# Context columns of seven key and value tiles computed right behind the feed-forward part

**Trace summary.** One profiled execution on the slowest core, in us unless ns is written; L12 is line 12 of the kernel. 1 busy time (PEld: TensorE's weight loads), 2 busy tenths in 40 slices (PEclk: granted clock), 3 DMA queues, 4 the chain that ended last, 5 costly groups with the idle time before them and its releaser, 6 DMA issues. The chain is left out here.

```text
span 3459.5 us, 59413 instructions
## 1 busy us (share of the span) xinstructions
PE 3237.1 (94%) x24436; PEld 3021.6 (87%) x24452; DVE 1679.3 (49%) x2815; ACT 1338.9 (39%) x2369; POOL 479.2 (14%) x471
## 2 busy tenths in 40 slices
PE   6999999999899899997989888999998899889998
PEld 5999987787678899996889878999997789879997
DVE  3666643547734456664435673222227536643234
ACT  3222322347623332234337663212125547542324
POOL 1110010036400010011013201001010104110100
PEclk9999999999999999998999999999999999989999
DMA  4444422111022234541101321111123112412222
GB/s 141 165 163 169 145 80 74 53 64 38 26 85 98 96 130 171 176 172 59 56 18 39 123 99 50 62 62 62 62 69 109 64 36 51 144 58 95 86 95 89
DMA packets 90715, 314.07 MB, mean 91 GB/s; under 512 B 10128, under 2 KB 14480, under 8 KB 90320
## 3 DMA queue, kind: packets, MB, share of 16 engines
q1 hardware_dynamic: 86736, 296.06, 25.4%
q0 software_dynamic: 3280, 13.68, 1.2%
q10 hardware_dynamic: 432, 0.52, 0.0%
HBM read 302.62 MB, written 2.10 MB: 88 GB/s over the span
## 5 line engine op out<-in xcount | busy, mean ns | idle before, releaser
L2292 DVE TENSOR_TENSOR r_Wbasel<-r_Wf,r_Wbaseh 128x1024 fp32r<-128x1024 f32 (+1 forms) x292 | 363.6, 1246 | 546.5 <-ACT r_Wbaseh L1677 546.2
L1677 ACT ACTIVATE r_Wbaseh<-r_Wf 128x1024 fp32r<-128x1024 f32 (+1 forms) x292 | 301.7, 1037 | 466.2 <-PE PS L1095 358.3
L1093 PE MATMUL PS<-r_X2h,r_Wbaseh 128*128 128x256 f32 (+1 forms) x1336 | 410.5, 307 | 30.6 <-DVE r_X2l L2505 16.1
L1093 PE MATMUL PS<-r_X1h,r_Wbaseh 128*128 128x264 f32 (+2 forms) x1216 | 391.2, 322 | 17.6 <-DVE r_Wbasel L2292 11.4
L1095 PE MATMUL PS<-r_X2h,r_Wbasel 128*128 128x256 f32 (+1 forms) x1336 | 402.5, 301 | 0.0
L1094 PE MATMUL PS<-r_X2l,r_Wbaseh 128*128 128x256 f32 (+1 forms) x1336 | 400.4, 300 | 0.0
L1094 PE MATMUL PS<-r_X1l,r_Wbaseh 128*128 128x264 f32 (+2 forms) x1216 | 378.8, 311 | 0.0
L1095 PE MATMUL PS<-r_X1h,r_Wbasel 128*128 128x264 f32 (+2 forms) x1216 | 378.2, 311 | 0.0
L2292 DVE TENSOR_TENSOR r_Wtopl<-r_Wf,r_Wtoph 128x1024 fp32r<-128x1024 f32 (+1 forms) x165 | 197.3, 1197 | 285.1 <-ACT r_Wtoph L1677 285.0
L1093 PEld LDWEIGHTS PS<-r_X2h,r_Wbaseh 128*128 128x128 f32 x1336 | 256.2, 192 | 45.6 <-ACT r_XC L1851 9.5
L1094 PEld LDWEIGHTS PS<-r_X2l,r_Wbaseh 128*128 128x128 f32 x1336 | 258.6, 194 | 11.1 <-issue 2.6
(11 more groups left out here) (412 smaller groups left out, 8848.8 us busy)
## 6 DMA issues: line engine op xcount, KB each, us to landing
r_Wf<-in_wmod SPq DMA_DIRECT2D x96, 512.0 KB, 3.6
r_Wf<-in_f_in SPq DMA_DIRECT2D x88, 512.0 KB, 4.4
r_Wf<-in_g_in SPq DMA_DIRECT2D x88, 512.0 KB, 3.5
r_Wf<-in_g_out SPq DMA_DIRECT2D x56, 448.0 KB, 3.3
r_Wf<-in_w_o SPq DMA_DIRECT2D x40, 512.0 KB, 4.5
r_Wf<-in_f_out SPq DMA_DIRECT2D x32, 448.0 KB, 4.2
r_Wf<-in_f_out SPq DMA_DIRECT2D x16, 512.0 KB, 4.4
r_Wf<-in_g_out SPq DMA_DIRECT2D x16, 512.0 KB, 3.5
```

The source lines that it names most:

```text
L1093: self.e.matmul(o, wh, xh, start=first, stop=False)
L1677: e.activation(p.w(i, cols)[0], p.Wf[:, i % NW, 0:cols], ACT.Copy).then_inc(*p.hi.did(i))
L2292: e.tensor_tensor(l, p.Wf[:, i % NW, 0:cols], h.bitcast(F32), ALU.subtract).then_inc(*p.lo.did(i))
```

**Timings so far.**

| | before |
|---|---|
| median of 3 runs | 3466.53 us (3465.51 to 3469.93) |
| profiled execution | 3461.35 us, span 3459.5 us |
| TensorE matmul busy | 3237.1 us, 94% of the span |
| TensorE weight load busy | 3021.6 us, 87% |
| VectorE busy | 1679.3 us, 49% |
| ScalarE busy | 1338.9 us, 39% |
| GpSimd busy | 479.2 us, 14% |
| mean granted TensorE clock | 0.972 |
| DMA | 314.07 MB, mean 91 GB/s |

**Task.**

```python
for l in range(DEPTH_2):
    need_ctx_out = l < DEPTH_2 - 1
    ...
    h = modulate(x, sh1, sc1)
    hc = modulate(ctx, sh1x, sc1x)
    y, yc = mixing_sublayer(h, hc, ...)
...
def mixing_sublayer(h, hc, w_in, ...):
    qa, ka, va, zb, qc, kc, vc = split_cols(h @ w_in, IN_SIZES_2)
    qa_x, ka_x, va_x, zb_x, qc_x, kc_x, vc_x = split_cols(hc @ w_in, IN_SIZES_2)
    ...
```

**Change tried.** In each layer, the context columns of seven tiles (KA steps 6, 8, 9 and the four value tiles) become items at the head of `projection_items`, each with a weight tile of its own, with up to three weight tiles split ahead. In `projections` the same seven tiles are loaded again and multiplied with the latent columns alone. VT has four buffers in place of three. VectorE copies the context values into VT when they are made, and the waits for a free VT buffer are gone. The norm's waits of the first tile of a chunk are taken by whichever item comes first (`entered`).

```diff
-        self.VT, _ = at("VT", [128, 3, 768], F32, p)
+        self.VT, _ = at("VT", [128, 4, 768], F32, p)
...
+def own_chunks(l, s):
+
+    chs = qk_item(l, s)[3] if s < 10 else QS[0]
+    return chs[:1] if s in (6, 8, 9) or s >= 10 else chs
...
 def projection_items(l, gate):
-    items = []
+    items = [(("ahead", 3), 0, None)] + [(("qk", l, s, True, True, 0), 2.8, gate(0)) for s in (6, 8, 9)]
+    items += [(("vc", l, m), 2.8, gate(0)) for m in range(4)]
     heads = head_items(l)
...
+    items.append((("ahead", AHEAD), 0, None))
...
+        elif what == "vc":
+            l, m = a
+            N = p.norms[f"a{l}"]
+            self.tile_item("w2_v", (l, m), 8, p.X2, 16, N.chunks[0], ("v", l, m, 1), (p.dve, ("v", l, m, 1)), True, True,
+                           self.entered(N, 0))
...
-                self.lin(f"w2_{nm}", (l, m), 8, p.X2, 16, chs, ("qk", l, s), lambda c: (p.act, ("qk", l, s, c)))
+                self.lin(f"w2_{nm}", (l, m), 8, p.X2, 16, own_chunks(l, s), ("qk", l, s), lambda c: (p.act, ("qk", l, s, c)))
...
-                self.lin("w2_v", (l, m), 8, p.X2, 16, QS[0], ("v", l, m),
-                         lambda c: (p.dve if c else p.act, ("v", l, m, c)))
+                self.lin("w2_v", (l, m), 8, p.X2, 16, own_chunks(l, s), ("v", l, m),
+                         lambda c: (p.act, ("v", l, m, c)))
...
-                if m == 3:
-                    e.wait_ge(*p.mm.of(("vt", l, 0)))
-                e.activation(by_columns(p.VT[:, m % 3, 0:512]), by_rows(p.psb(p.bank(("v", l, m, 0)))),
+                e.activation(by_columns(p.VT[:, m, 0:512]), by_rows(p.psb(p.bank(("v", l, m, 0)))),
                              ACT.Copy).then_inc(*p.act.did(("v", l, m, 0)))
...
+        elif what == "vc":
+            l, m = a
+            self.begin_tile("w2_v", a, 1024, True)
+            e.wait_ge(*p.mm.of(("v", l, m, 1)))
+            e.tensor_copy(p.VT[:, m, 512:768], p.psb(p.bank(("v", l, m, 1)), 256)).then_inc(*p.dve.did(("v", l, m, 1)))
+            self.end_tile("w2_v", a, True)
...
-            if 10 <= s < 14:
-                m = s - 10
-                e.wait_ge(*p.mm.of(("v", l, m, 1)))
-                if m == 3:
-                    e.wait_ge(*p.mm.of(("vt", l, 0)))
-                e.tensor_copy(p.VT[:, m % 3, 512:768], p.psb(p.bank(("v", l, m, 1)), 256)).then_inc(
-                    *p.dve.did(("v", l, m, 1)))
```

More of the change, by code:

```diff
@@ L1059, in begin @@
         self.empty, self.held, self.closed, self.events = self.p.slot_numbers("base"), {}, set(), {}
-        self.parts, self.turn = {}, {}
+        self.parts, self.turn, self.inside = {}, {}, set()
     def take(self, key, *freed, n=1, part=None):
@@ L1253, in step, with entered @@
             self.tile_item(f"w2_{nm}", (l, m), 8, p.X2, 16, N.chunks[c], ("qk3", l, s, c),
-                           (p.act, ("qk3", l, s, c)), first, last,
-                           (lambda k: N.out(c, k)) if s == 0 or (l == 1 and s == 2) else None)
+                           (p.act, ("qk3", l, s, c)), first, last, self.entered(N, c))
+        elif what == "vc":
[3 more added lines that the diff above has]
+                           self.entered(N, 0))
         elif what == "tick":
             self.tick(*a)
+    def entered(self, N, c):
+        if (N.id, c) in self.inside:
+            return None
+        self.inside.add((N.id, c))
+        return lambda k: N.out(c, k)
     def output_item(self, l, m, c, ks):
@@ L1626, in value_turn @@
         for j, (a, z) in enumerate(VALUE_TILES if m < 3 else PLAIN_TILES):
-            t = e.transpose(p.psb2(b, 128 * j, 128 * j + 128, z - a), p.VT[:, m % 3, a:z], p.IDF)
+            t = e.transpose(p.psb2(b, 128 * j, 128 * j + 128, z - a), p.VT[:, m, a:z], p.IDF)
         t.then_inc(*p.mm.did(("vt", l, m)))
@@ L1775, in step @@
             self.end_tile(f"w2_{nm}", (l, m), last)
+        elif what == "vc":
+            self.lin("w2_v", a)
         elif what == "tick":
@@ L2123, in projections @@
             if s < 10:
-                for c, (c0, n) in enumerate(chs):
+                for c, (c0, n) in enumerate(own_chunks(l, s)):
                     e.wait_ge(*p.mm.of(("qk", l, s, c)))
```

**Forecast.** TensorE was taken to bound the kernel, with idle gaps around the norms. Fill 9 + 15, clock +3 and splits -3 gave 24 us saved, so 3442 us, range 3428 to 3457 us.

**Effect.** The edit hardly moved the run time (-0.29%).

The changed kernel takes 3456.57 us, the median of 9 runs (3451.67 to 3460.77). The kernel before takes 3466.53 us beside it, the median of 9 runs (3460.08 to 3469.93). The ratio is 0.9971, with a 95% interval from 0.9961 to 0.9981: 10 us faster, 6.6 to 13.5 us by the interval. 24 us were forecast.

The account below looks back on a forecast made before the run.

Parts of the forecast that it names:

- That TensorE has gaps there, and that ready matmuls can fill them: Around both layers' norms TensorE idles 15.2 + 22.8 = 38.0 us; about 20 us of ready matmuls per layer moves there.
- The fill, put at 9 us in layer 0 and 15 us in layer 1: Seven context tiles per layer, moved ahead of the latent tiles, save 9 us in layer 0 and 15 us in layer 1.
- the chain that the forecast named: Steps of the latent tokens' norm, whose waits end TensorE's idle time; X2l waits are 5.5 us and 7.8 us.
- The granted clock, put at +3 us: Around the norms the granted clock is 0.88 and 0.83; a fuller TensorE holds more of it, saving 3 us.
- The splits, put at -3 us: Splitting 14 added weight tiles adds 9 us of VectorE work per layer; it fits but delays the norm chain, costing 3 us.
- The way to slower that was named: Splits and copies queued ahead of norm steps cancel the fill; shorter tiles then wait for head norms: 3476 us; slower 0.05.
- The projections behind: Right behind the norms, the projections are full of matmuls; work taken out of them comes off the end.

**Why the saving was forecast at more than twice its size.**

Some of the numbers below are lengths of a layer's stretch in the traces, from its norms to the transpositions behind its attention. In layer 0 it takes 364.7 us in the kernels with the old order there (the mean of three) and 360.2 us in those with the order of the change; in layer 1 it takes 359.97 us before and 356.29 us with the change.

**Main cause of the measured outcome.** The kernel became 10 us faster (ratio 0.9971, 0.9961 to 0.9981), since the context columns of seven tiles in each layer (the fill), whose data were ready, went into time in which TensorE waited for the norm of the latent tokens. It became no faster than that since the weight tiles loaded anew for them must be split by ScalarE and VectorE, in the same in-order queues that compute that norm. In layer 1 the norm of the last chunk then ends 13.8 us later. With the seven tiles sharing one weight tile, so that 12 of the 14 added tiles with their loads and splits are gone and all the added matmuls stay, the kernel was about 21 us faster than before (ratio 0.994, 0.9919 to 0.9962). So the splits took back about half of what the fill is worth. The loads, which that kernel also leaves out, are not the cause as far as the traces show: no wait in these stretches of the changed kernel is ended by a DMA.

**That TensorE has gaps there, and that ready matmuls can fill them: right.** It was idle 15.2 us in layer 0 and 22.8 us in layer 1. In layer 0 the 5.5 us wait for the normalised latent tokens is gone in the changed kernel, and in layer 1 the waits for partial sums inside the norm fell from 6.6 to 0.6 us. With the change in layer 1 alone the kernel was 6.6 us faster (ratio 0.9981, 0.9971 to 0.9991). Layer 0's stretch is 4.5 us shorter with the change, layer 1's 3.7 us. A tile of the fill was put at 2.9 us, and it is that at full clock (24 matmuls, 120 ns apart).

**The fill, put at 9 us in layer 0 and 15 us in layer 1: too high.** With 12 of the 14 splits taken away, layer 0's stretch was 7.7 us shorter (364.7 - 357.05) and layer 1's was 11.0 us shorter (359.97 - 348.98), 18.7 us in all, the clock included. Fill and clock together were put at 27 us. The forecast said that some gaps would not take the fill, but allowed too little for them. In that kernel a wait of 5.6 us for a partial sum of the norm in layer 0 (4.7 us before) and one of 5.0 us for the last residual in layer 1 (3.9 us before) stand, each with a context tile ready right behind the step that waits. TensorE takes its matmuls in the fixed order, and the order has the norm's step first. In layer 0, 3.1 us more are waits for the squares of the head norms, which are no part of the chain that the forecast named and stayed as they were.

**The granted clock, put at +3 us: it gave nothing.** From 1590 to 1720 us and from 2660 to 2720 us the kernel before lost 0.12 x 70 + 0.17 x 60 = 18.6 us to a clock under full speed, counted as one minus the granted clock times the stretch. The changed kernel lost 0.08 x 64 + 0.16 x 73 + 0.06 x 60 = 20.4 us in the stretches that answer to them. Over the whole stretches of both layers it is 30.8 us before and 31.5 us with the change, which in single executions is no difference. Gaps of 5 to 10 us remained, and behind a gap the matmuls of the fill run at the low level as well: the added tile right behind the 5.0 us wait in layer 1 took 5.2 us, where one at full clock takes 3.0 us.

**The splits, put at -3 us: this is the step that failed most.** The forecast read VectorE as busy 38.6 of 60 us, found room for 9 us of splits in each layer, and took 3 us off for delay. The room was there: VectorE is busy 47.9 of 73 us in the changed kernel. But what counts is where a split stands in the queue. Between the two halves of the norm's last step, in the middle chunk of layer 1, stood two splits and a copy. The first split waited 4.25 us for ScalarE, whose own part stood behind the norm's first half, and the second half, which could have run, started 7 us late (9.5 us behind the first instead of 2.5 us). Further splits stood among the steps of the last chunk's norm. By the traces the splits cost 18.7 - 8.2 = 10.5 us, by the timed ratios about 21 - 10 = 11 us. With the two splits and the copy put behind the second half, and nothing else moved, TensorE's waits for the norm in layer 1 fell from 11.2 to 4.9 us and that layer's stretch by 3.4 us; the kernel took 3450.82 us against 3467.03 us before (ratio 0.995, 0.9936 to 0.9964). The rest of the cost lies in splits at other places, which no run moved one by one.

**The way to slower that was named had the right mechanism in its first half.** It said that the splits and copies stand ahead of the norm's steps and that the norm grows by as much as the fill gives. The norm grew by 13.8 us in layer 1, the fill is 20 us, and the splits ate about half the gain, not all of it. Its second half did not come: the waits for the head norms are 3.1 us in layer 0 and 1.2 us in layer 1, as before.

**The projections behind: right.** They stay full. TensorE is busy 57.4 and 59.6 of 60 us in the two stretches behind, where it was 60 of 60; what is missing are waits for the head norms, which the kernel before has ahead of that stretch.

With the measured terms the sum is 18.7 - 10.5 = 8.2 us by the traces, and 10 us was timed; 24 us were forecast. Of the 14 us that are missing by the timed ratios, about 8 are the splits (11 us instead of 3) and about 6 the fill with the clock (21 us instead of 27). By the traces the two misses are 7.5 and 8.3 us, so about equal. The 10.5 us rest on single executions, whose stretches vary by up to 2.4 us in code that is the same, and the intervals of the two timed ratios (0.9961 to 0.9981 and 0.9919 to 0.9962) just touch.

**What to carry to other kernels.**

Filler for one engine is free only if all that feeds it is free too. Ask of each engine that prepares the operands what stands behind the added instruction in its queue, and not how busy the engine is on average: here VectorE was idle a third of the stretch, and 16 us of added splits, in both layers together, still delayed the critical norm by 13.8 us in one of them. When work is woven into a chain of steps, keep pairs that follow at once together; an instruction that itself waits for another engine costs the chain its wait as well as its duration. Here this brought 3.4 us in one layer with the fill in place, and nothing measurable without it.

Before counting an idle interval as room, look at what stands on each side of it in the engine's order. A gap takes only what stands ahead of the step that waits; a ready tile one place behind it leaves the gap as it is.

**What the runs showed of the hardware that was not expected.**

- In the changed kernel consecutive matmuls of the projections start 120 ns apart with 256 columns and 232 ns apart with 512 columns (medians), at full granted clock. Cutting a chunk of 512 columns in two would cost TensorE little: two of 256 take 240 ns where one of 512 takes 232 ns.
- The Trainium skill, "TensorE: Matmul & The Clock Gate", section "Back-to-back issue gap", has about N / 2.4 + 2.5 ns for the isolated gap at full clock, which is 109 ns for 256 columns and 216 ns for 512, and about 131 ns for 512 columns in a sustained stream of weight loads and matmuls. These traces, which are such streams, have 120 and 232 ns, and the measurement decides here.
- In layer 1 of the changed kernel the granted clock fell to the low level (1.2 GHz) in the 5.0 us gap and in the 9.6 us gap and stayed low past their ends: from 2673.5 to 2680.3 us, with the gap over at 2674.6 us, and from 2714.5 to 2731.6 us, with the gap over at 2722.05 us. Behind the 9.6 us wait the first 12 matmuls took 2.9 us. In the kernel with the middle chunk's halves together it stayed at full speed (2.4 GHz) through a gap of 2.1 us, and the 12 matmuls behind it took 1.7 us.
